# Another walking order of tokens and PSUM columns in the matmuls of the three perceptrons' first layers

**Trace summary.** The page is one execution under the profiler, slowest core; times in us unless marked ns, Lnnn a source line. Parts: engine busy times, 40 slices in busy tenths (PEclk is TensorE's granted clock), DMA queues, the critical chain, the costliest instruction groups (busy, mean ns, idle before and its releaser), DMA issues.

```text
span 2743.7 us, 33523 instructions
## 1 busy us (share of the span) xinstructions
PE 2635.2 (96%) x13651; PEld 2176.8 (79%) x13651; DVE 1467.4 (53%) x2485; ACT 1123.9 (41%) x1845; POOL 386.0 (14%) x284
## 2 busy tenths in 40 slices
PE   6998899999999999999998999999999999999998
PEld 5776577888888987787886988889788886988888
DVE  5276856255333279898873643333734743742334
ACT  4355344244332243645654443323542553542323
POOL 0121123110000024453110110000000100100000
PEclk8999899999999999999999999999999999999999
DMA  7333223433333323312421233333221341333331
GB/s 247 106 99 95 63 69 99 124 104 92 93 92 97 96 79 85 85 39 81 142 82 42 74 104 92 94 98 89 75 81 35 106 125 46 90 95 92 96 97 62
DMA packets 468969, 251.30 MB, mean 92 GB/s; under 512 B 15582, under 2 KB 463666, under 8 KB 468815
## 3 DMA queue, kind: packets, MB, share of 16 engines
q1 hardware_dynamic: 466260, 242.56, 30.9%
q0 software_dynamic: 1840, 5.59, 0.7%
q10 hardware_dynamic: 715, 1.01, 0.1%
HBM read 247.00 MB, written 2.13 MB: 91 GB/s over the span
## 4 chain that ended last, share of the span: by engine, by line
PE 83%; DVE 11%; ACT 4%; issue 1%; DMA 1%; POOL 0%; SPq 0%; DVEq 0%; ACTq 0%; POOLq 0%
PE ps L943 20%; PE ps L947 20%; PE ps L945 20%; PE ps L869 3%; PE ps L865 3%; PE ps L867 3%; DVE ps L2511 2%; PE ps L883 1%; PE ps L1437 1%; PE ps L1107 1%; PE ps L885 1%; PE ps L896 1%; PE ps L1122 1%; DVE arena_f L2599 1%; PE ps L1416 1%
## 5 line engine op out<-in xcount | busy, mean ns | idle before, releaser
L943 PE MATMUL ps<-XH,wh 128*128 128x512 f32 (+2 forms) x1896 | 768.8, 405 | 5.2 <-ACT XH L1848 2.2
L947 PE MATMUL ps<-XH,w_r 128*128 128x512 f32 (+2 forms) x1896 | 753.7, 398 | 8.2 <-POOL w_r L3509 5.3
L945 PE MATMUL ps<-XL,wh 128*128 128x512 f32 x1776 | 708.8, 399 | 2.8 <-DVE XL L2917 2.8
L2391 DVE TENSOR_TENSOR w_r<-w_f,wh 128x1024 fp32r<-128x1024 f32 (+1 forms) x317 | 379.6, 1201 | 567.0 <-ACT wh L1580 566.9
L1580 ACT ACTIVATE wh<-w_f 128x1024 fp32r<-128x1024 f32 (+2 forms) x407 | 410.5, 1012 | 380.7 <-PE ps L947 215.8
L943 PEld LDWEIGHTS ps<-XH,wh 128*128 128x128 f32 (+2 forms) x1896 | 359.4, 190 | 113.0 <-issue 20.1
L947 PEld LDWEIGHTS ps<-XH,w_r 128*128 128x128 f32 (+2 forms) x1896 | 357.5, 189 | 96.1 <-POOL w_r L3509 6.2
L945 PEld LDWEIGHTS ps<-XL,wh 128*128 128x128 f32 x1776 | 335.6, 189 | 85.0 <-issue 4.1
L945 PE MATMUL ps<-arena_r,wh 128*128 128x512 f32 (+1 forms) x936 | 341.3, 365 | 0.0
L943 PE MATMUL ps<-arena_r,wh 128*128 128x512 f32 (+1 forms) x726 | 263.3, 363 | 1.4 <-ACT wh L1580 1.4
L947 PE MATMUL ps<-arena_r,w_r 128*128 128x512 f32 (+1 forms) x726 | 257.7, 355 | 2.5 <-DVE w_r L2391 2.5
(11 more groups left out here) (399 smaller groups left out, 3757.7 us busy)
## 6 DMA issues: line engine op xcount, KB each, us to landing
w_f<-in_mlp_w SPq DMA_DIRECT2D x126, 512.0 KB, 4.1
w_f<-in_w_ff SPq DMA_DIRECT2D x63, 512.0 KB, 4.1
w_f<-in_w_in SPq DMA_DIRECT2D x49, 512.0 KB, 3.8
w_f<-in_ada_w SPq DMA_DIRECT2D x35, 512.0 KB, 3.9
w_f<-in_even_w_in SPq DMA_DIRECT2D x35, 512.0 KB, 3.8
w_f<-in_odd_w_in SPq DMA_DIRECT2D x23, 512.0 KB, 3.8
w_f<-in_even_w_out SPq DMA_DIRECT2D x16, 512.0 KB, 4.1
w_f<-in_xa_w_v SPq DMA_DIRECT2D x16, 512.0 KB, 4.0
```

Source lines behind the costliest of these rows:

```text
L943: e.matmul(b, hi[:, k, :], xh, start=u.first and k == 0, stop=False)
L945: e.matmul(b, hi[:, k, :], xl, start=False, stop=False)
L947: last = e.matmul(b, lo[:, k, :], xh, start=False, stop=u.final and k == u.kc - 1)
L2391: e.tensor_tensor(flat(u, 1), flat(u, 0), high_flat(u).bitcast(F32), ALU.subtract).then_inc(dve.sem, dve.up("low", u.n))
```

**Starting point.**

| | before |
|---|---|
| time, median of 2 runs | 2749.48 us (2749.34 to 2749.61) |
| profiled execution, span | 2743.7 us |
| PE busy | 2635.2 us, 96% of the span, 13651 matmuls |
| PE weight loads busy | 2176.8 us, 79% |
| VectorE, ScalarE, GpSimd busy | 53%, 41%, 14% |
| DMA | 92 GB/s mean |
| chain that ended last | PE 83%, VectorE 11%, ScalarE 4% |

**Reference program.**

```python
# first block
u2 = rmsnorm(x, norm_mlp[l]) * (1.0 + scale2) + shift2
h = jnp.square(jax.nn.relu(u2 @ w_ff1[l]))
x = x + gate2 * (h @ w_ff2[l])
# the two blocks behind it: the same with mlp_w1_2, mlp_w2_2 and a layer norm at the end
```

**Patch.** For units of a first layer that `products` works, the moving operand and the PSUM output get a view in which their 512 columns are split into h equal parts, and the matmul takes c adjacent columns from each part in turn. The pair (h, c) goes by the unit's number modulo 8; (1, S) leaves the order as it was. Both operands use the same view, so each token's result lands where it did. Units 3 to 31 give three units with (1, S), three with (2, 2), three with (2, 4), and four with each of (2, 8), (2, 16), (2, 32), (4, 4) and (4, 32). The count of matmuls, their sizes, the weights, the waits and all other engines' code stay.

```diff
+ORDERS = ((1, S), (2, 2), (2, 4), (2, 8), (2, 16), (2, 32), (4, 4), (4, 32))
...
+            def moving(u, a):
+
+                h, c = ORDERS[u.m % len(ORDERS)] if u.name[0] == "ff1" else (1, S)
+                return a if h == 1 else a.rearrange("p (h b c) -> p b h c", h=h, c=c)
+
             def products(us, part=None):
 
-                outs = [(lin.of(*u.out) if part == 1 else bank_of(u))[0:u.cols, 0:u.tokens] for u in us]
+                outs = [moving(u, (lin.of(*u.out) if part == 1 else bank_of(u))[0:u.cols, 0:u.tokens]) for u in us]
                 for k in range(us[0].kc) if part is None else range(part * KC // 2, (part + 1) * KC // 2):
                     for u, b in zip(us, outs):
                         hi, lo = chunks(high_flat(u), u.kc, u.cols), chunks(flat(u, 1), u.kc, u.cols)
-                        xh, xl = chunk_of(u, k)
+                        xh, xl = (moving(u, v) for v in chunk_of(u, k))
```

**Predicted.** The prediction took TensorE alone to bound the kernel where the change acts, with the weight load and ScalarE hidden. Its sum was 2749.5 + 0 = 2749.5 us, predicted as 2750 us, range 2745 to 2802 us.

**Effect.** Slower: a run takes 1.4% more time than it did.

| | before | changed |
|---|---|---|
| time, median of 2 runs | 2749.48 us | 2789.74 us (2789.14 to 2790.34) |
| ratio | | 1.0142, 95% interval 1.0112 to 1.0171 |
| profiled execution, span | 2743.7 us | 2787.1 us |
| PE busy | 2635.2 us | 2678.4 us |

The change costs 40.3 us, 1.4%: slower, and clearly so, yet within 2%. The profiled spans differ by 43.4 us and PE's busy time by 43.2 us, so the whole loss is TensorE's. The median times differ by 3 us less than the spans: the profiled execution of the kernel before was some 3 us shorter than its two timed runs, as far as its span tells. Nothing was lost to another engine: VectorE, ScalarE and GpSimd have the busy times of before within 1.4 us.

The account below looks back on a forecast made before the run.

Parts of the forecast that it names:

- TensorE alone sets the pace there: In the three first layers TensorE is busy for all of 60 us, so a longer matmul lengthens the whole time.
- a milder form of the rival: In the reordered matmuls only the shortest runs pay; the time ends below 2% slower, which widens the range upward.
- at least two adjacent words, in both memories, are enough for a column per cycle: In 1,872 first-layer matmuls, 8 adjacent bytes keep a column per cycle: 231 ns stay 231, so 0 us are added.
- the change's term: Effect of the new order on 1,872 first-layer matmuls, 432 us of the span: forecast as 0 us.
- The rival, a cycle (0.42 ns) for each jump: In the 1,872 matmuls each jump costs one cycle: 66 us, ending at 2815 us; slower by over 2%: 0.24.
- a walk with jumps gives no reason to win any of the 18 ns: On the 1,872 matmuls at best 18 ns each, 34 us, were left to win, none expected; faster by over 2%: 0.02.

**Why the prediction was right on the outcome, and which step missed.**

- **TensorE alone sets the pace there: right.** A stretch of 60 us inside a first layer held 260 matmuls without a gap before and 235 to 238 after, with no idle time of PE and the clock fully granted. The span grew by 43.4 us and PE's busy time by 43.2, so each nanosecond of a matmul did reach the end.
- **The forecast of about 2750 us, with 2745 to 2802 and "within 2%" as the likeliest outcome: the time, 2789.74 us, lies in the range, but 40 us above the forecast value.** The range held because a milder form of the rival, the shortest runs paying alone, had been allowed for, and because the dearest order stood on only 216 of the 1,872 matmuls with a walk. With runs of two words in seven of the eight orders the kernel took 3149.3 us (one run), about 400 us more than before.
- **That at least two adjacent words, in both memories, are enough for a column per cycle: this is the step that failed.** It made the change's term zero, and the term was 40.3 us. It is right for PSUM. With the walk on the PSUM output alone the kernel took 2750.40 us, ratio 1.0002, and every matmul 232 ns. It is wrong for the moving operand in SBUF. With the walk on the tokens alone the kernel took 2795.59 us, ratio 1.0170, and each order cost what it cost in the changed kernel, within 0.1 ns.
- **The main cause:** reading the moving operand from SBUF in runs of two words, each of which covers half of an aligned group of four (a group that starts on a multiple of four words, counted from the tile's start). Runs of two words from two halves in turn cost 335 ns per matmul instead of 232, which over 216 matmuls is 22.2 us, half of the loss. With that one order put back the kernel took 2768.88 us, 20.9 us less. The length of a run alone does not set the price: runs of four from 16 parts cost 245 ns when they began on a multiple of four words and 442 when they began two words later. Nor is every broken group dear: single words from two halves in turn break all of them, and a matmul cost 216 ns. So the runs show which orders are dear; what inside the read makes them so is not shown.
- **The rest of the loss, about 21 us by the prices per matmul, comes from orders that read whole aligned groups**, 10.0 of them from four parts taking turns by four. Those pay 2.5 to 35 ns per matmul. Part of it hangs on where the parts lie: two halves taking turns by four cost 251 ns at 256 words apart and 240 at 272. What makes the remainder stays open.
- **The rival, a cycle (0.42 ns) for each jump, 2815 us in all:** it sized two parts taking turns by two well, 107 ns against 103 measured, and the rest too high, 53 ns against 19 for two parts by four and 53 against 35 for four parts by four. As a mechanism it is refuted. With the same 256 jumps, four to 128 parts taking turns by two cost 202 to 257 ns in excess (with PSUM walking too). On the tokens' side alone, runs of four from 16 parts with the same 128 jumps cost 13 ns in excess when aligned and 210 when shifted by two words. With 512 jumps, two halves taking turns by single words cost 16 ns less than reading in order.
- **That a walk with jumps gives no reason to win any of the 18 ns that a matmul takes above 213, the least that the prediction allowed for 512 columns: wrong too.** Two halves taking turns by one word were read in 215.9 ns, while units of the same run that read in order took 232.1. None of the change's orders is that one, so it earned nothing here.
- The Trainium skill's "SBUF — State Buffer", Door 1: The DMA port swizzle, says that SBUF has 16-byte cachelines, that at least two consecutive hits on one are needed to absorb the access latency, and that each access that crosses to a new line pays a penalty. The runs agree that groups of 16 bytes matter. Two hits were not enough: 16 parts taking turns by four words, begun two words late so that each run has two hits on either of two lines, cost 442 ns instead of 232. Nor did each crossing pay: two halves taking turns by single words, where every word lies in another line than the one ahead of it, cost 216. The measurements decide.

**What to carry to other kernels.**

Where TensorE is busy throughout, the layout of the moving operand in SBUF is a term of its own: keep fp32r tokens in runs that cover whole groups of four words, aligned to the tile's start, and measure a strided read before trusting it, since it doubled the matmul in the worst orders here. The order of the PSUM output was free in all seven orders of the change, down to runs of two words from two halves, so if columns must be permuted, permute them there. And where one change mixes several variants over units of equal size, the distance between the instructions that empty the banks gives each variant's price from a single trace, as long as each of them starts as soon as the unit's last matmul ends.

**What the runs showed that was not expected.**

- One matmul of 512 fp32r columns read in order takes 232 ns; read as single words from two halves 256 words apart it takes 215.9, 16 ns less. Only the read was changed between the two, so at least 16 of the 232 ns belong to how the moving operand is read. Why alternating halves read faster is not shown, and this order was run on the tokens' side alone.
- Single words from 16 parts in turn cost 434 ns, about as much as pairs from 4 to 128 parts (434 to 489) and as misaligned fours from 16 parts (442). So with 16 parts in turn, breaking the groups more finely did not cost more.
- A shift of two words costs an operand read in order almost nothing: 233.7 against 232.1 ns. With two halves in turn it costs a lot: runs of 4 go from 252 to 334, runs of 8 from 243 to 350.
